# Sixteen input tiles of a down projection as seven block products instead of eight

### Which function is being tuned?

```python
def _conv_gated_mlp(h, w_up, conv_w, conv_b, w_down):
    hid = h @ w_up
    c = hid.shape[-1]
    hid = lax.conv_general_dilated(
        hid, conv_w.reshape(CONV_W, 1, c), window_strides=(1,),
        padding=((CONV_W // 2, CONV_W // 2),),
        dimension_numbers=('NWC', 'WIO', 'NWC'), feature_group_count=c) + conv_b
    a, b = jnp.split(hid, 2, axis=-1)
    return (jax.nn.gelu(a) * b) @ w_down
...
        h2 = _rmsnorm(x, g_pre_ffn)
        x = x + _rmsnorm(_conv_gated_mlp(h2, w_up, conv_w, conv_b, w_down), g_post_ffn)
```

### What was edited?

Input tiles 0 to 5 stay as they were. Tiles 6 to 21 form a 2x2 block matrix (two blocks of eight tiles by two halves of the tokens), the weights a 2x2 block matrix of 1024x512, and their product is made from seven block products. Those are `A11`, `S1`, `A12`, `S2`, `S4`, `S3`, `A22`, of two chunks each. A chunk of a block product is used for two token groups and 512 columns, 24 matmuls. The weight sums: `S1` is a chain buffer to which a DMA adds, `S2` is that buffer with another block added by DMA, `S4` is one VectorE sum of the chain and the `A12` chunk, and `S3` is a fresh load to which a DMA adds. The operand sums of the activations are made by VectorE, then split in high (ScalarE) and low (VectorE), 128x2048 each. Partial sums that enter two outputs are copied out of PSUM by ScalarE. The six plain tiles are used in two passes: four of the eight outputs at the start, the other four at the end, for which their three chunks are loaded and split once more.

```diff
+ROW_K, ROW_BLOCK = 6, 8
+ROW_A11, ROW_S1, ROW_A12, ROW_S2, ROW_S4, ROW_S3, ROW_A22, ROW_AGAIN = 3, 5, 7, 9, 11, 13, 15, 17
...
+            def add_chunk(dst, c, h):
+                e.dma_start(dst, W[c:c + 1].rearrange("a p c -> (a p) c"), accum_op=ALU.add).then_inc(s_ca[h], 16)
...
+            for h in range(2):
+                e.wait_ge(s_c3[h], 16)
+                add_chunk(raw[:, 1 - h, :], c11 + h, h)
...
+            def row_high(u, src):
+                e.wait_ge(s_dm, row_use(u - 2))
+                e.activation(whi[:, u % 2, :], src, ACT.Copy).then_inc(s_whi, whi_out.up())
...
+            row_high_loaded(2)
+            e.wait_ge(s_ts, 1)
+            operand_high(op2h[:], t1_sum)
+            operand_high(op0h[:], q21)
+            row_high_loaded(ROW_A11)
+            row_high_loaded(ROW_A11 + 1)
...
+                    row_high(u + h, chain[:, h, :])
+                    if u == ROW_S4 and h == 0:
+                        row_copies(ROW_S2, bank_21, row_copy_2)
+                        e.wait_ge(s_ts, 3)
+                        operand_high(op1h[:], q12)
...
+            e.wait_ge(s_cr[0], 48)
+            row_high(ROW_AGAIN + 2, chain[:, 0, :])
...
+            row_low_raw(2)
+            e.wait_ge(s_xt, 2 * TB)
+            e.wait_ge(s_val, val.now())
+            token_sum(t1_sum, q11, q12, ALU.subtract)
+            e.wait_ge(s_ts, 1)
+            token_sum(q11, t1_sum, q22, ALU.add)
+            token_sum(q12, q12, q22, ALU.subtract)
+            row_low_raw(ROW_A11)
+            operand_low(3, op2l, t1_sum, op2h)
+            operand_low(4, op0l, q21, op0h)
+            row_low_raw(ROW_A11 + 1)
...
+            row_low(ROW_AGAIN + 2, chain[:, 0, :])
+            e.wait_ge(s_gout, 16)
+            e.wait_ge(s_sqv, sqv.next(4))
+            for b, d in ((2, 1), (3, 1), (0, 0), (1, 0)):
+                early_half(b, d)
+            for i in range(2):
+                e.wait_ge(s_dm, 45 + i)
+                z0 = zr[:, 2 + i, 0:T]
+                TT(z0, bank_12[i], row_copy_2[i], ALU.subtract).then_inc(s_dr, 1)
+                e.wait_ge(s_sqv, sqv.next())
+                TT(z0, z0, gout[:, 0:T], ALU.mult).then_inc(s_do, own.up())
+                output_row(2 + i)
+            for i in range(2):
+                e.wait_ge(s_dm, 47 + i)
+                e.wait_ge(s_sqv, sqv.next())
+                TT(zr[:, i, T:], bank_21[i], gout[:, T:], ALU.mult).then_inc(s_do, own.up())
+                output_row(i)
...
             for b in range(TB - 1):
                 turn_x(b)
+            for u in range(ROW_A11):
                 e.wait_ge(s_w, w_in.next())
+                for b, d in ((0, 0), (1, 0), (2, 1), (3, 1)):
+                    if u == 0 and b == 2:
+                        turn_x(TB - 1)
+                    part_done(plain_rows(u, b, d, u == 0, u == ROW_A11 - 1))
+            e.wait_ge(s_tok, 2)
+            block_rows(ROW_A11, bank_21, op1h, op1l, True)
...
+            late = ((2, 0), (3, 0), (0, 1), (1, 1))
             e.wait_ge(s_w, w_in.next())
+            for b, d in late:
+                part_done(plain_rows(ROW_AGAIN, b, d))
             e.wait_ge(s_w, w_in.next())
+            for n, (b, d) in enumerate(late):
+                plain_rows(ROW_AGAIN + 1, b, d)
+                if n == 0:
+                    e.wait_ge(s_w, w_in.next())
+                part_done(plain_rows(ROW_AGAIN + 2, b, d, last=True))
```

More of the change, by code:

```diff
@@ L74 @@
 UP_FREES = (0, 1, 3, 4, 5, 6, 2, 7)
+ROW_K, ROW_BLOCK = 6, 8
+ROW_USES = 20
+ROW_A11, ROW_S1, ROW_A12, ROW_S2, ROW_S4, ROW_S3, ROW_A22, ROW_AGAIN = 3, 5, 7, 9, 11, 13, 15, 17
+ROW_ORDER = (2, 3, 0, 1)
 S_CHUNKS = S_SV + S_U + S_SGU + S_RET + S_AR + S_RO + S_OUT + S_UP + S_DOWN
@@ L165, in program @@
         wlo = sb("w_lo", [P, 2, CH], F32R)
+        op2h, op2l = phase(("row_operand2_hi", [P, ROW_BLOCK, T // 2], F32R),
+                           ("row_operand2_lo", [P, ROW_BLOCK, T // 2], F32R))
         x = sb("x", [P, KT, T])
@@ L191, in program @@
         sb("to_512_bytes", [P, 92])
+        op0h, op0l = phase(("row_operand0_hi", [P, ROW_BLOCK, T // 2], F32R),
+                           ("row_operand0_lo", [P, ROW_BLOCK, T // 2], F32R))
         zr, xr = phase(("z_rows", [P, TB, D], F32), ("x_rows", [P, TB, D], F32))
@@ L234, in program @@
             ("og_lo", [P, KT, T], F32R), ("sig_ar", [P, KT, T], F32))
+        a6h, a6l, af, chain, op1h, op1l = phase(
+            ("act_first_hi", [P, ROW_K, T], F32R), ("act_first_lo", [P, ROW_K, T], F32R),
+            ("act_rest", [P, 2 * ROW_BLOCK, T], F32), ("w_chain", [P, 2, CH], F32),
+            ("row_operand1_hi", [P, ROW_BLOCK, T // 2], F32R), ("row_operand1_lo", [P, ROW_BLOCK, T // 2], F32R))
         z, wo = phase(("z", [P, KT, T], F32), ("w_out", [P, S_OUT, 2, CH], F32R))
@@ L330, in program @@
         s_cv = sem("kept_act_ready")
+        s_cr = [sem("chain_loaded0"), sem("chain_loaded1")]
+        s_c3 = [sem("third_begun0"), sem("third_begun1")]
+        s_ca = [sem("sum_by_dma0"), sem("sum_by_dma1")]
+        s_ws = sem("chain_sum_ready")
+        s_dm = sem("row_part_done")
+        s_dc = sem("row_product_copied")
+        s_dt = sem("row_product_taken")
+        s_ts = sem("row_token_sum")
+        s_th = sem("row_operand_high")
+        s_tok = sem("row_operand_ready")
+        s_dr = sem("row_half_ready")
         rstd_c = sq[:, 1, :]
@@ L345, in program, with row_use, row_part @@
         halves = (slice(0, TH), slice(TH, T))
+        bank_11, bank_21, bank_12, bank_22 = ([rows[b][d] for b in bs] for bs, d in
+                                              (((0, 1), 0), ((0, 1), 1), ((2, 3), 0), ((2, 3), 1)))
+        q11, q12, q21, q22 = (af[:, k:k + ROW_BLOCK, h] for k in (0, ROW_BLOCK) for h in halves)
+        t1_sum = x[:, KT // 2:, :].rearrange("p a (b c) -> p (a b) c", b=2)
+        row_copy_1, row_copy_2, row_copy_5 = [tA[:, 0:T], tB[:, 0:T]], [tC[:], tD[:]], [ssum[:], rstd[:]]
+        def row_use(u):
+            return 4 * u + 4 if u < ROW_A11 else 12 + 2 * (u - 2) if u < ROW_AGAIN else 44
+        def row_part(u, i):
+            return row_use(u) - 1 + i
         ident = cst[:, C_ID:C_ID + P]
@@ L431, in spot_freed @@
             return UP_FREES[n] if n < RING else n
+        row_bases = []
         block = ctx.enter_context(nc.Block())
@@ L578, in _, with row_load @@
             n += S_RET + S_AR + S_RO + S_OUT + S_UP
+            c11, c21, c22, c12 = (n + ROW_K // 2 + 2 * i for i in range(4))
+            def row_load(dst, c, landed):
+                e.dma_start(dst, W[c:c + 1].rearrange("a p c -> (a p) c")).then_inc(landed, 16)
+            for h in range(2):
+                row_load(chain[:, h, :], c21 + h, s_cr[h])
             load(n, 0)
@@ L582, in _ @@
             load(n + 1, 1)
-            stage(n + 2, S_DOWN // 2 - 1)
-            load(n + S_DOWN - 1, 0)
+            row_base = w_free.now() + 1
+            row_bases.append(row_base)
+            made = lambda u: row_base + u
+            e.wait_ge(s_w, made(0))
+            row_load(raw[:, 0, :], n + 2, s_raw[0])
+            for h in range(2):
+                e.wait_ge(s_w, made(1 + h))
+                row_load(raw[:, 1 - h, :], c11 + h, s_raw[1 - h])
+            for h in range(2):
+                e.wait_ge(s_w, made(ROW_A11 + h))
+                row_load(raw[:, 1 - h, :], c12 + h, s_raw[1 - h])
+            for h in range(2):
+                e.wait_ge(s_ws, 1 + h)
+                row_load(raw[:, 1 - h, :], c21 + h, s_c3[h])
+            for h in range(2):
+                e.wait_ge(s_w, made(ROW_S4 + h))
+                row_load(chain[:, h, :], c22 + h, s_cr[h])
+            for h in range(2):
+                e.wait_ge(s_w, made(ROW_S3 + h))
+                row_load(raw[:, 1 - h, :], n + h, s_raw[1 - h])
+            e.wait_ge(s_w, made(ROW_A22))
+            row_load(chain[:, 0, :], n + 2, s_cr[0])
             for j in range(2 * TB):
-                b, cs = j // 2, slice(j % 2 * T, j % 2 * T + T)
+                b, cs = ROW_ORDER[j // 2], slice(j % 2 * T, j % 2 * T + T)
                 e.wait_ge(s_fin, j + 1)
@@ L665, in _ @@
                 add_squares()
+            c11 = N_CHUNKS - S_DOWN + ROW_K // 2
+            c22 = c11 + 4
+            def add_chunk(dst, c, h):
+                e.dma_start(dst, W[c:c + 1].rearrange("a p c -> (a p) c"), accum_op=ALU.add).then_inc(s_ca[h], 16)
+            for h in range(2):
+                e.wait_ge(s_cr[h], 16)
+                add_chunk(chain[:, h, :], c22 + h, h)
+            for h in range(2):
+                e.wait_ge(s_w, row_bases[0] + ROW_S1 + h)
+                add_chunk(chain[:, h, :], c11 + h, h)
+            for h in range(2):
+                e.wait_ge(s_c3[h], 16)
+                add_chunk(raw[:, 1 - h, :], c11 + h, h)
         @block.scalar
@@ L1416, in act_high, with operand_high @@
             def act_high(m):
-                e.wait_ge(s_val, val.next())
-                hi(tile(acth, m), tD[:])
+                if m < ROW_K:
```

(213 more changed lines are left out.)

### What does the profiler show before the change?

One profiled execution on the slowest core, in us unless ns is written; L12 is line 12 of the kernel. 1 busy time (PEld: TensorE's weight loads), 2 busy tenths in 40 slices (PEclk: granted clock), 3 DMA queues, 4 the chain that ended last, 5 costly groups with the idle time before them and its releaser, 6 DMA issues.

```text
span 2135.9 us, 32082 instructions
## 1 busy us (share of the span) xinstructions
PE 2127.5 (100%) x12404; PEld 1862.8 (87%) x12404; DVE 1648.7 (77%) x2600; ACT 1073.9 (50%) x1817; POOL 131.4 (6%) x177
## 2 busy tenths in 40 slices
PE   9999999999999999999999999999999999999998
PEld 7888889999888878889999888888888899888887
DVE  7999988888867999988888866655766579888723
ACT  5788555555535687565555444333545344222312
POOL 0010001111010110001110010000000000000000
PEclk9999999999999999999999999999999999999999
DMA  5221247775333211246765323223222231222222
GB/s 195 72 81 63 97 117 174 185 191 149 109 114 111 88 64 62 99 123 177 190 181 141 128 95 137 90 99 116 90 94 84 99 119 60 98 98 98 100 91 76
DMA packets 60034, 243.18 MB, mean 114 GB/s; under 512 B 7376, under 2 KB 8144, under 8 KB 42640
## 3 DMA queue, kind: packets, MB, share of 16 engines
q1 hardware_dynamic: 46960, 218.47, 29.3%
q0 software_dynamic: 12672, 23.07, 6.7%
q10 hardware_dynamic: 288, 0.14, 0.0%
HBM read 235.76 MB, written 2.10 MB: 111 GB/s over the span
## 4 chain that ended last, share of the span: by engine, by line
PE 96%; DVE 2%; ACT 1%; DMA 0%; issue 0%; SPq 0%; DVEq 0%
PE mm L2527 20%; PE mm L2529 20%; PE mm L2528 20%; PE sp L2527 10%; PE sp L2529 10%; PE sp L2528 10%; PE ob L2812 1%; PE sp L2784 1%; PE sp L2799 1%; DVE conv_y L1609 1%; PE ob L2792 0%; PE sp L2801 0%; PE ob L2528 0%; PE ob L2527 0%; PE ob L2529 0%; ACT probs L752 0%
## 5 line engine op out<-in xcount | busy, mean ns | idle before, releaser
L2527 PE MATMUL mm<-in_hi,w_hi 128*128 128x512 f32 (+1 forms) x1536 | 541.0, 352 | 0.7 <-DVE in_lo L1531 0.4
L2529 PE MATMUL mm<-in_hi,w_lo 128*128 128x512 f32 (+1 forms) x1536 | 536.2, 349 | 0.0
L2528 PE MATMUL mm<-in_lo,w_hi 128*128 128x512 f32 (+1 forms) x1536 | 536.2, 349 | 0.0
L1497 DVE TENSOR_TENSOR w_lo<-w_raw,w_hi 128x2048 fp32r<-128x2048 f32 (+1 forms) x111 | 245.1, 2208 | 155.1 <-ACT w_hi L696 146.7
L696 ACT ACTIVATE w_hi<-w_raw 128x2048 fp32r<-128x2048 f32 (+2 forms) x112 | 209.4, 1870 | 291.8 <-PE mm L2529 184.5
L2527 PEld LDWEIGHTS mm<-in_hi,w_hi 128*128 128x128 f32 x1536 | 288.6, 188 | 41.6 <-issue 3.4
L2529 PEld LDWEIGHTS mm<-in_hi,w_lo 128*128 128x128 f32 x1536 | 288.6, 188 | 38.0
L2528 PEld LDWEIGHTS mm<-in_lo,w_hi 128*128 128x128 f32 x1536 | 288.7, 188 | 36.2
L945 ACT ACTIVATE w_hi<-w_raw 128x512 fp32r<-128x512 f32 x206 | 126.7, 626 | 188.7 <-DVE w_raw L1911 88.2
L2527 PE MATMUL sp<-in_hi,w_hi 128*128 128x256 f32 (+1 forms) x544 | 177.4, 326 | 0.0
L2529 PE MATMUL sp<-in_hi,w_lo 128*128 128x256 f32 (+1 forms) x544 | 177.3, 326 | 0.0
(11 more groups left out here) (525 smaller groups left out, 4755.5 us busy)
## 6 DMA issues: line engine op xcount, KB each, us to landing
w_raw<-in_w_dram SPq DMA_DIRECT2D x135, 1024.0 KB, 4.8
w_raw<-in_w_dram SPq DMA_DIRECT2D x85, 512.0 KB, 6.0
w_raw<-in_w_dram POOLq DMA_DIRECT2D x44, 256.0 KB, 4.2
w_third_sum<-in_w_dram SPq DMA_DIRECT2D x44, 256.0 KB, 6.4
w_third_sum<-in_w_dram POOLq DMA_DIRECT2D x44, 256.0 KB, 4.9
w_raw<-in_w_dram SPq DMA_DIRECT2D x8, 768.0 KB, 4.2
x<-in_x_dram SPq DMA_DIRECT2D x8, 256.0 KB, 6.3
out_dram<-z_rows SPq DMA_DIRECT2D x8, 256.0 KB, 2.0
```

What stands on the lines that cost most here:

```text
L1497: TT(wlo[:, slot, first:cols], raw[:, slot, first:cols], r32(whi[:, slot, first:cols]), ALU.subtract).then_inc(s_w, w_out.up())
L2527: MM(out, ah, bh, start=first, stop=False, **kw)
L2528: MM(out, ah, bl, start=False, stop=False, **kw)
L2529: return MM(out, al, bh, start=False, stop=last, **kw)
```

### How fast was the old version?

| What | Before |
|---|---|
| Median time | 2137.32 us |
| Span of the profiled execution | 2135.9 us |
| TensorE (PE) busy | 2127.5 us, 100% of the span |
| VectorE (DVE) busy | 1648.7 us, 77% |
| ScalarE (ACT) busy | 1073.9 us, 50% |
| TensorE's granted clock | 9 tenths or more in all 40 slices |
| Chain that ended last | PE 96%, DVE 2%, ACT 1% |
| 1 MB weight load, from issue to landing | 4.8 us |
| 256 KB transfer that adds into SBUF (first block), to landing | 4.2 and 4.9 us |
| Software DMA queue, which carries only those adding transfers | 23.07 MB, 6.7% of 16 engines' span |

### Faster or slower?

New time over old: 1.0028, so close to no change.

| | Before | After |
|---|---|---|
| Median time | 2137.54 us (2136.96 to 2138.1, 9 runs) | 2143.39 us (2142.12 to 2144.93, 9 runs) |
| Ratio, after to before | | 1.0028, 95% interval 1.0018 to 1.0037 |
| Span of the profiled execution | 2135.9 us | 2141.0 us |
| TensorE (PE) busy, matmuls | 2127.5 us, 12404 | 2121.3 us, 12356 |
| VectorE (DVE) busy | 1648.7 us | 1693.2 us |

The kernel became 5.85 us slower, though TensorE runs 48 matmuls fewer. Up to the down projection the time did not change: its first matmul starts at 2009.43 us, against 2009.59 before. The rest is in the last 130 us. The first view is the timeline of TensorE, ScalarE and VectorE in the changed kernel; brackets hold the idle time before an instruction and what ended it.

What follows compares the result with a forecast made beforehand. TensorE was taken to bound the down projection. The terms, 2137.3 - 10.9 (fewer matmuls) + 11.5 (five waits) + 2 (row work at the end), came near 2140, stated as 2139 us because some waits might be shorter; range 2133.5 to 2145.

Steps and rivals of the forecast that it cites:

- the last turn: Down projection: TensorE reaches its last turn near 2012.3, the last bank is taken only near 2014.1, a wait of 1.8 us.
- The gain: Down projection on TensorE: 16 of 176 tile products, 48 matmuls at 0.227 us, are left out, 10.9 us less.
- before A11: Ahead of A11's first matmul: chunk 2's split and two operands come before A11's high part, a wait of about 4.0 us.
- before S4's second half: Second chunk of S4: its split waits behind copies and one operand, 1.4 us.
- before the last chunk: Last pass: the very last chunk can be split only when the chunk two back is used up, 2.9 us.
- The 1.4 us for A11's second half: Second chunk of A11: it waits behind two operand low parts, 1.4 us.
- The adding transfers look early enough: DMA adds for the weight sums: 1 MB needs some 6.5 us at the software queue's rate, so no wait was counted.
- The way to a much slower kernel: S3's second half: a 1 MB add takes four times 4.9 us, comes some 20 us late; near 2159 us; slower had 0.23.
- The 2 us that VectorE's row work was to add at the end: Kernel end: VectorE does four early halves after the last split, then four rows, so its last addition comes some 2 us later.

### Why was the prediction right about the place and too low in the time?

The forecast was 2139 us with no change as the likeliest outcome; the time is 2143.39 us, inside the range, but a loss of 0.28% (0.18 to 0.37) that is small and clear of noise. That it lies in the range is partly luck: the sum left out 6.1 us and counted 3.4 us that did not come.

The main cause of the outcome: the block form takes 48 matmuls, 10.9 us, off TensorE, and TensorE then stands still or runs slowly for 16.1 us, mainly because the next weight chunk's high and low parts are made too late by ScalarE and VectorE. With four of the five waits taken away, the fifth shortened, and the same 48 matmuls fewer, the kernel took 2130.42 us, 13.0 us less than the change as it was made and 7.1 us less than the kernel before.

Point by point (A11, S1, A12, S2, S4, S3 and A22 are the seven block products in their order, each of two chunks, its halves; the last turn is TensorE's last turn of `x` to token rows):

- The gain was right: 16 tile products fewer, 48 matmuls at 0.227 us. The kernel without those waits shows the down projection 7.7 us shorter on TensorE; the other 3.2 us are two waits of 0.7 and 0.6 us and single late matmuls.
- The waits were found and sized nearly as they came. For the last turn, which waits for VectorE to empty a bank, 1.8 us was forecast and 1.5 measured; before A11 4.0 and 4.0; before S4's second half 1.4 and 1.3; before the last chunk 2.9 and 3.2. With the A11 chunks split ahead of the operand sums the 3.84 us wait was gone and the kernel took 2140.25 us; with the last chunk split into a free buffer it took 2140.61 us.
- The 1.4 us for A11's second half did not come as a wait: the first half behind the long wait ran partly at half clock and took long enough to hide it. At full clock the second half would have come due near 2038.0 us, and its low part was done near 2039.0; so about 1.0 of the 1.7 us of half clock there stand in place of this wait.
- "The adding transfers look early enough", at 6.5 us for 1 MB, was wrong. S3's adds took 12.5 us beside the loads of the A22 chunks, and S3's second half held TensorE for 1.8 us. With all six adds left out the kernel took 2141.18 us, and with only those loads held back until the adds had landed (in 10.7 us) 2141.13 us: the adds cost some 2 us, and the cost comes from their overlap with these loads. The way to a much slower kernel that was named, an add of some 20 us and near 2159 us in all, did not come. The Trainium skill, "Trainium Kernel Development and Optimization", Key Constraints, says that transfers issued from the SP, ACT and POOL queues run on the same 16 DMA engines and interleave; the trace agrees, with a DMA share of 1.02 in the 10 us in which these adds and loads overlap.
- The step that failed most is the sum itself: it priced a wait at its length. Behind the 3.84 and the 3.03 us waits the granted clock fell from 1.00 to 0.50, and 15 matmuls took 3.1 us more than at full clock; other single matmuls behind waits added about 1.2 us. The Trainium skill, "TensorE: Matmul & The Clock Gate", Part 1: The HAM clock gate, says that an idle TensorE is put back to 1.2 GHz, and that the number of slow matmuls at a kernel's start varies from run to run; the traces agree with the first at 0.42 to 0.43 us a matmul behind these waits, and show the second in mid-kernel.
- The 2 us that VectorE's row work was to add at the end did not show: TensorE itself was held up and slowed in the last pass, and the row work kept up with it. From the last matmul's start to the end it is 5.9 us, and was 5.8. With the last wait alone taken away the row work did show: 7.1 us from that start to the end.

Forecast: -10.9 + 11.5 + 2 = +2.6 us, of which some 1 us was then taken off to say 2139. Measured on TensorE: -10.9 + 16.1 = +5.2 us, and the tail unchanged; the profiled executions differ by 5.1 us, the medians by 5.85, and the rest has no row. The two terms that were left out, the half clock with the late matmuls behind the waits (4.3 us) and S3's adds (1.8 us), outweigh the two that did not come (1.4 and 2 us).

### What carries over to other kernels?

Before a change that takes work off the engine that bounds a stage, write down for each chunk when its operand is ready, with everything that stands ahead of it in the same engine's stream; here four of five waits could be read that way, and taking the waits away, mostly by moving splits ahead of work that is needed later, turned +5.85 us into -7.1. A wait taken away can uncover the next one: with A11's wait gone, S3's grew by 1.0 us in the trace. Price a wait of some microseconds on TensorE above its own length (here by 0 to 2.6 us of half clock), and price a transfer by what else moves in the same microseconds.

### What did the runs show of the hardware?

- The same 3.03 us wait before the last chunk was followed by 7 half-clock matmuls in the changed kernel's profiled execution, by 12 with the A11 chunks split first, by 12 with the six adds left out, by 13 with the loads of the A22 chunks held back until S3's adds had landed, and by none with the A11 chunks split first and those loads held back. At 0.2 us each that is 0 to 2.6 us. Whether this is what spreads the times is not shown: they lie between 2142.12 and 2144.93 us with the waits and between 2130.09 and 2131.34 us with most of them gone, but the kernel before, which has no such wait in this stage, also ranged once from 2136.58 to 2139.39 us.
- A shorter wait can be followed by it too: in the kernel with the last chunk in a free buffer, 7 half-clock matmuls came behind the 1.78 us wait for S3's second half, where the changed kernel had none behind 1.69 us.
- An add of 1 MB into SBUF landed in 7.8 us in the median of the four chain adds, in 10.7 us for S3's two adds with the loads of the A22 chunks held back, and in 12.5 us beside those loads; plain loads of 1 MB take 4.8 us in the median.
